# The first unit of weights in two halves by rows, the vectors issued by ScalarE, and constant products around the transposes of x

## The chip, the cores and the metric

The kernel runs on one core of one Trainium2 chip. The metric is the device time of one execution in microseconds (us). A core has five engines that run their own instruction streams and wait for each other by semaphores: TensorE (PE in the rows, its weight loads PEld), VectorE (DVE), ScalarE (ACT), GpSimd (POOL) and SyncE (SP). Any of SP, ACT and POOL can issue DMA transfers between the memory of the chip and the on-chip buffer; in the rows, issues stand as SPq, ACTq and POOLq.

## The reference, cut to what matters

```python
# x: (1, 256, 1024) float32; one layer
def hybrid_mixer(x, w_in, ...):
    proj = x @ w_in                        # (1024, 4616): q, k, v, z, b, a, sq, sk, sv, lru_x, lru_y
    (dn_q, dn_k, dn_v, dn_z, dn_b, dn_a, sb_q, sb_k, sb_v, lru_x, lru_y) = jnp.split(proj, IN_SPLITS, axis=-1)
    qkv = silu(causal_depthwise_conv(concat([dn_q, dn_k, dn_v]), dn_conv_w))
    beta = sigmoid(dn_b)
    g = -exp(dn_a_log) * softplus(dn_a + dn_dt_bias)
    # gated DeltaNet (o_a), stick-breaking attention (y_b), RG-LRU (y_c)
    gates = sigmoid(x @ w_merge + b_merge)
    merged = gates[0] * (y_a @ w_up_dn) + gates[1] * (y_b @ w_up_sb) + gates[2] * (y_c @ w_up_lru)
    return merged @ w_out

x = layer_norm(DEEPNORM_ALPHA * x + hybrid_mixer(...), ln1_g, ln1_b)
# router, top group, top 2 of its experts, 16 experts: (silu(x @ w1) * (x @ w3)) @ w2
x = layer_norm(DEEPNORM_ALPHA * x + grouped_moe(...), ln2_g, ln2_b)
```

All weights are float32. The change touches only the first microseconds: the load and transpose of x and the first products of `x @ w_in`.

## The kernel before, in words

**Arithmetic.** Every product of x with weights is made of three: both operands are split into a rounded part (hi, type fp32r) and the remainder (lo), and hi*hi, hi*lo and lo*hi are summed in PSUM. ACT makes the rounded part (a copy to fp32r), DVE or POOL the remainder (a subtraction), PE multiplies.

**Units.** The columns of `w_in` and `w_merge` are taken in 30 units of 256 columns, each 1024 x 256 float32 (1 MB). Partition p of the buffer holds rows 8p to 8p+7 of a unit, so a unit lies as 128 partitions x 2048 (eight rows, k = 0 to 7, of 256). x is transposed on PE to match: 16 transposes (8 values of k, two halves c of the 256 tokens), through the constant matrix `ident`, into banks 0 to 3 of PSUM, two k to a bank. A unit's products (`run_unit`) are: for each half j of its columns, for each k, w_hi with xh and w_hi with xl (32 products, `hi_products`, line 887), then w_lo with xh (16 products, `lo_products`, line 898). Raw units stand in four slots of the tile `ring`, rounded units in two slots of `w_hi`, remainders in four slots of `w_lo`; a load of unit n waits until unit n-4 has been used (`wait_used`, semaphore `unit_psum`).

**Queues at the start.** Each engine works down its list in order; a wait holds up all behind it.

- SP issues the two halves of x, unit 0, ten loads of small vectors into the rows of one tile (`load_vectors`, 121 rows of 512 bytes, line 412), unit 1, then `load_small` (line 415 on: `w_ba`, 8 columns of `w_in` for the gates b and a, in runs of 32 bytes; two vectors by head; the router's bias), units 2 and 3, and then each next unit when its slot is free.
- POOL makes the constants (`ident` first, then zeros and masks), and later the remainders of units 2 and on (line 566).
- ACT loads its function table, rounds x bank by bank (line 605, `xh`, four instructions of 128 x 512), waits for unit 0 and rounds it (line 599), waits for all four loads of `load_small`, rounds `w_ba`, rounds unit 1, issues four loads of the RG-LRU's blocks (line 616), and then goes on with units and activations.
- PE waits for `ident` and for each half of x, transposes, waits for all of xh and xl, runs unit 0, transposes the vectors' rows (behind `rows_in`), runs the 24 products of `w_ba` (line 934, behind `ba_split`), unit 1, a small transpose, units 2 to 4, and on.
- DVE makes xl bank by bank (line 1296), the remainders of unit 0 (line 1301), of `w_ba` and of unit 1, copies the transposed vectors (`cols`), and then runs the convolutions.

After the mixer (until some 345 us) come the router and the experts, whose weights (100 MB) SP issues into 19 places; the first ones wait for steps of the mixer, the rest for places that have been used.

Of the kernel before, what the change touches and what calls it, by code (L numbers as in the profile page):

```python
# [33 lines left out]
P = 128  # L34
# [53 lines left out]
def hybrid_layer(nc: bass.Bass, x, w_in, dn_conv_w, dn_a_log, dn_dt_bias, dn_norm_w, lru_conv_w,  # L88
# [3 lines left out]
    with ExitStack() as ctx:  # L92
# [3 lines left out]
        def sem(name):  # L96
            return ctx.enter_context(nc.semaphore(name))
# [162 lines left out]
        def bank(b):  # L260
            return ps[:, b, :]

        def heads(b):
            return bank(b).rearrange("p (h t) -> p h t", h=4)


        S = {n: sem(n) for n in """x_in_0 x_in_1 rows_in small_in bd_in bd_zeroed ln_in ln2_in out_stored consts
            xT_psum rows_psum ident_ready xh_ready xl_ready hi_ready lo_first lo_ready lo_out1 out_loaded ba_hi_ready ba_split
            cols_ready ba_psum ba_copied ba_tok
# [116 lines left out]
        def _(sp):  # L386
# [10 lines left out]

            def load_vectors():

                for first, n, src in ((C_DNW, 48, dn_conv_w[0].rearrange("w (c p) -> w c p", p=P)),  # L400
                                      (C_LW, 16, lru_conv_w[0].rearrange("w (c p) -> w c p", p=P)),
                                      (C_LCB, 4, lru_conv_b[0].rearrange("(c p) -> c p", p=P)),
                                      (C_BA, 4, lru_b_a[0].rearrange("(c p) -> c p", p=P)),
                                      (C_BX, 4, lru_b_x[0].rearrange("(c p) -> c p", p=P)),
                                      (C_LAM, 4, lru_lambda[0].rearrange("(c p) -> c p", p=P)),
                                      (C_BM, 24, b_merge[0].rearrange("(c p) -> c p", p=P)),
                                      (C_NW, 1, dn_norm_w),
                                      (C_LG, 8, ln1_g[0].rearrange("(c p) -> c p", p=P)),
                                      (C_LB, 8, ln1_b[0].rearrange("(c p) -> c p", p=P))):
                    if len(src.shape) == 3:  # L410
                        src = src.rearrange("w c p -> (w c) p")
                    sp.dma_start(rows[first:first + n, :], src).then_inc(S["rows_in"], 16)

            def load_small():
                sp.dma_start(w_ba[:], w_in[0, :, BA0:BA0 + 8].rearrange("(p k) n -> p k n", k=KD)
                              ).then_inc(S["small_in"], 16)
                sp.dma_start(heads4[:, 0, :], dn_a_log[0].partition_broadcast(P)).then_inc(S["small_in"], 16)
                sp.dma_start(heads4[:, 1, :], dn_dt_bias[0].partition_broadcast(P)).then_inc(S["small_in"], 16)
                sp.dma_start(b_rt[:], b_router.partition_broadcast(P)).then_inc(S["small_in"], 16)
# [22 lines left out]
            for n in range(UP0 + 5):  # L442
                if n >= RAW_SLOTS:
                    wait_used(sp, n - RAW_SLOTS)
                if n == 1:
                    load_vectors()
                if n == 2:
                    load_small()
                if n == 8:
                    load_router()  # L450
                load_dense(n)
            sp.wait_ge(S["yb_psum"], 1)
# [58 lines left out]
        def _(pool):  # L511
            step = in_order(pool, "pool_order")
            step(nc.gpsimd.memset(ident[:], 0.0))
            step(nc.gpsimd.affine_select(out=ident[:], in_=ident[:], compare_op=ALU.not_equal, fill=1.0,
                                         base=0, pattern=[[-1, P]], channel_multiplier=1), "ident_ready")
            step(nc.gpsimd.memset(tmp4[:, 3, :], 0.0), "bd_zeroed")
            nc.gpsimd.memset(ones[:], 1.0)
# [36 lines left out]
            for n, size in enumerate([1] + LEVELS):  # L554
# [3 lines left out]
                    channel_multiplier=-1)  # L558
            step(end, "consts")

# [30 lines left out]
        def _(act):  # L591
# [9 lines left out]


            for b in range(4):
                act.wait_ge(S["xT_psum"], b + 1)
                nc.scalar.activation(flat(xh[:, 2 * b:2 * b + 2, :]), bank(b), ACT.Copy
                                     ).then_inc(S["xh_ready"], 1)
            split_hi(0)
            act.wait_ge(S["small_in"], 16 * 4)
            nc.scalar.activation(ba_hi[:], w_ba[:], ACT.Copy).then_inc(S["ba_hi_ready"], 1)
            split_hi(1)  # L610

            act.wait_ge(S["bd_zeroed"], 1)
            for n, w in enumerate((lru_w_a, lru_w_x)):
# [28 lines left out]
            def silu(v):  # L642
# [10 lines left out]

            act.wait_ge(S["g_abs"], 1)
            step(nc.scalar.activation(beta.rearrange("p (c h) -> p c h", c=TC),
                                      bank(7)[:, 256:272].rearrange("p (c e) -> p c e", c=TC)[:, :, 0:4],
# [194 lines left out]
        def _(pe):  # L851
# [6 lines left out]

            pe.wait_ge(S["ident_ready"], 1)
            for c in range(TC):  # L860
                pe.wait_ge(S[f"x_in_{c}"], 16)
                for k in range(KD):
                    last = tr(bank(k // 2)[:, (k % 2) * T + c * P:(k % 2) * T + (c + 1) * P],
                              xin[:, c, k:D:KD])
                    if c == TC - 1 and k % 2:
                        last.then_inc(S["xT_psum"], 1)
            pe.wait_ge(S["xh_ready"], 4)
            pe.wait_ge(S["xl_ready"], 4)

# [21 lines left out]
            def lo_products(n, dst, w_cols, ks, x_hi, js):  # L891
# [8 lines left out]
                return last  # L900

            def run_unit(u, parts=(0, 1, 2, 3)):


                kind, _, c, n = unit(u)
                if u >= 3 and 0 in parts:
                    if u - 3 < CONV_UNITS:
                        pe.wait_ge(S["conv_done"], u - 2)
                    else:
                        pe.wait_ge(S["unit_read"], u - 2 - CONV_UNITS)  # L910
                dst = [bank(u % 3)[:, j * T:(j + 1) * T] for j in range(2)]
                if n is None:
                    pe.wait_ge(S["xc_ready"], 4)
                    pe.wait_ge(S["bd_in"], 16 * 4)
                    for j in range(2):
                        last = mm(dst[j], w_bd[:, 0 if kind == "ga" else 1, c + j, :], xc[:, c + j, :],
                                  start=True, stop=True)
                else:
                    for part in parts:
                        if part < 2:  # L920
                            hi_products(n, dst, (0, P), KD, xh, xl, (part,))
                        else:
                            last = lo_products(n, dst, (0, P), KD, xh, (part - 2,))
                if 3 in parts:
                    last.then_inc(S["unit_psum"], 1)

            run_unit(0)
            pe.wait_ge(S["rows_in"], 16 * 10)
# [16 lines left out]

            pe.wait_ge(S["consts"], 1)
            pe.wait_ge(S["g_ready"], 1)
# [339 lines left out]
        def _(dve):  # L1287
# [11 lines left out]
            for n in range(LO_FIRST):  # L1299
                dve.wait_ge(S["hi_ready"], n + 1)  # L1300
                tt(w_lo[:, n, :], raw_unit(n), w_hi[:, n, :].bitcast(F32), ALU.subtract
                   ).then_inc(S["lo_first"], 1)
                if n == 0:
# [31 lines left out]
            dve.wait_ge(S["ba_tok"], 1)  # L1335
            dve.wait_ge(S["small_in"], 16 * 4)
            tok8 = bank(7)[:, 256:272].rearrange("p (c e) -> p c e", c=TC)
# [406 lines left out]
```

## Time and profile before

| | us |
|---|---|
| median of 3 runs | 576.29 (576.2 to 576.31) |
| the profiled execution, its own time | 575.45 |
| its span, first to last instruction | 573.7 |

| engine | busy us (share of the span) |
|---|---|
| PE | 528.0 (92%) |
| DVE | 241.8 (42%) |
| ACT | 218.9 (38%) |
| POOL | 218.9 (38%) |

The mean granted clock of TensorE was 0.974 of full speed. A busy share is a mean over the whole span and says little about a stretch of 20 us; what the change touches is read from timelines and windows of the first 30 us. The profile comes from one execution. A matmul's end is modelled and overlaps the next, so the pace of a run of products is read from their starts.

### The profile page before, as it was taken

To read this page: it belongs to the slowest core of one execution; us is meant where nothing else is said; L and a number is where in the kernel's file an instruction comes from. 1 tells how busy PE (TensorE), PEld (TensorE's weight loads), DVE (VectorE), ACT (ScalarE), POOL (GpSimd) and SP (SyncE) were. 2 spreads that over 40 slices of the span, in tenths; PEclk is the share of its full clock that TensorE was granted. 3 is DMA by queue.
4 is the path that set the end of the run, shared out by engine and by line. 5 is a ranking of instruction groups with operands and counts; after the bars stand their busy time and mean duration, and the time that the engine had idled before them with its cause. 6 is when DMAs were issued, how large, how long until landed. Compare 5 with 4: busy or idle time off the path is not lost.

```text
span 573.7 us, 8366 instructions
## 1 busy us (share of the span) xinstructions
PE 528.0 (92%) x3413; PEld 389.9 (68%) x3413; DVE 241.8 (42%) x372; ACT 218.9 (38%) x266; POOL 218.9 (38%) x191
## 2 busy tenths in 40 slices
PE   4999999999999999999987957999999999999891
PEld 3999979999998998889986845334443543354230
DVE  3499526623221894254798477111220202021006
ACT  3353692443354756779973052011210201020002
POOL 7376797835436684557799500000000000000000
PEclk9999999999999999999998986999999999999996
DMA  8755643424242442432879659999999999999971
GB/s 238 228 176 140 182 132 112 147 77 144 75 132 89 147 147 79 142 122 100 294 269 403 280 217 367 422 422 421 421 421 421 421 419 423 420 420 423 420 316 73
DMA packets 55580, 147.79 MB, mean 258 GB/s; under 512 B 6269, under 2 KB 37110, under 8 KB 43254
## 3 DMA queue, kind: packets, MB, share of 16 engines
q1 hardware_dynamic: 54166, 145.94, 66.9%
q0 software_dynamic: 288, 1.05, 0.5%
q8 instruction: 27, 0.44, 0.3%
q10 hardware_dynamic: 1088, 0.26, 0.2%
q14 instruction: 11, 0.09, 0.0%
HBM read 146.19 MB, written 1.05 MB: 257 GB/s over the span
## 4 chain that ended last, share of the span: by engine, by line
PE 67%; POOL 5%; DMA 5%; DVE 4%; ACT 2%; issue 2%; SPq 0%; DVEq 0%; POOLq 0%; ACTq 0%
PE ps L1208 25%; PE ps L887 13%; PE ps L898 6%; DMA ring<-in_moe_w_dram 5%; POOL w_lo L566 4%; PE ps L1193 3%; PE ps L856 3%; PE ps L1233 2%; PE ps L1157 2%; PE ps L1017 2%; PE ps L1010 2%; PE ps L1165 1%; POOL out_lo L566 1%; ACT w_hi L599 1%; PE ps L1099 1%
## 5 line engine op out<-in xcount | busy, mean ns | idle before, releaser
L566 POOL TENSOR_TENSOR w_lo<-ring,w_hi 128x512 fp32r<-128x512 f32 x136 | 183.8, 1384 | 101.6 <-ACT w_hi L599 101.3
L887 PE MATMUL ps<-xh,w_hi 128*128 128x256 f32 x480 | 121.4, 292 | 6.1 <-ACT w_hi L599 4.1
L887 PE MATMUL ps<-xl,w_hi 128*128 128x256 f32 x480 | 117.7, 284 | 0.0
L887 PEld LDWEIGHTS ps<-xh,w_hi 128*128 128x128 f32 x480 | 92.6, 193 | 8.3 <-issue 4.9
L887 PEld LDWEIGHTS ps<-xl,w_hi 128*128 128x128 f32 x480 | 92.7, 193 | 0.5 <-issue 0.5
L1208 PE MATMUL ps<-ring,qk 128*64 128x512 f32 x328 | 80.9, 593 | 2.5 <-DMA ring<-in_moe_w_dram 2.5
L599 ACT ACTIVATE w_hi<-ring 128x2048 fp32r<-128x2048 f32 x36 | 68.9, 1915 | 25.6 <-PE ps L898 18.1
L898 PE MATMUL ps<-xh,w_lo 128*128 128x256 f32 x480 | 64.6, 285 | 0.0
L898 PEld LDWEIGHTS ps<-xh,w_lo 128*128 128x128 f32 x480 | 60.1, 191 | 0.5 <-POOL w_lo L566 0.2
L1208 PEld LDWEIGHTS ps<-ring,qk 128*64 128x64 f32 x328 | 26.1, 137 | 47.1 <-issue 46.7
L1679 DVE TENSOR_TENSOR yT<-yT,ps 128x512 f32<-128x512 f32 x8 | 5.5, 688 | 103.1 <-PE ps L1208 103.1
L1208 PE MATMUL ps<-ring,yT 128*64 128x512 f32 x160 | 42.9, 595 | 0.0
L1208 PE MATMUL ps<-dn,qk 128*64 128x512 f32 x104 | 39.1, 593 | 1.3 <-DMA tmp<-in_moe_w_dram 1.3
L1691 DVE SCALAR_TENSOR_TENSOR y_slot_lo<-ps,small,y_slot_hi 128x512 fp32r<-128x512 f32 x16 | 12.0, 751 | 57.0 <-ACT y_slot_hi L836 57.0
L836 ACT ACTIVATE y_slot_hi<-ps,small 128x512 fp32r<-128x512 f32 x16 | 11.0, 688 | 54.8 <-PE ps L1208 54.8
L829 ACT ACTIVATE yT<-ps 128x512 f32<-128x512 f32 x8 | 4.8, 599 | 65.9 <-PE ps L856 65.9
L1208 PEld LDWEIGHTS ps<-ring,yT 128*64 128x64 f32 x160 | 13.2, 137 | 21.3 <-issue 20.5
L1208 PEld LDWEIGHTS ps<-dn,qk 128*64 128x64 f32 x104 | 12.0, 137 | 22.0 <-issue 22.0
L1208 PE MATMUL ps<-tmp,qk 128*64 128x512 f32 x56 | 25.3, 594 | 0.0
L827 ACT ACTIVATE yT<-ps 128x512 f32<-128x512 f32 x8 | 4.8, 598 | 53.1 <-PE ps L1208 53.1
L887 PE MATMUL ps<-held,w_hi 128*128 128x256 f32 x96 | 23.6, 286 | 0.3 <-DVE y_lo L1529 0.3
L887 PE MATMUL ps<-y_lo,w_hi 128*128 128x256 f32 x96 | 23.3, 283 | 0.0
(324 smaller groups left out, 877.3 us busy)
## 6 DMA issues: line engine op xcount, KB each, us to landing
ring<-in_moe_w_dram SPq DMA_DIRECT2D x61, 1024.0 KB, 19.8
dn<-in_moe_w_dram SPq DMA_DIRECT2D x20, 1024.0 KB, 22.2
ring<-in_w_in_dram SPq DMA_DIRECT2D x18, 1024.0 KB, 5.8
ring<-in_w_merge_dram SPq DMA_DIRECT2D x12, 1024.0 KB, 5.5
tmp<-in_moe_w_dram SPq DMA_DIRECT2D x10, 1024.0 KB, 20.7
xin<-in_moe_w_dram SPq DMA_DIRECT2D x5, 1024.0 KB, 24.8
ring<-in_w_out_dram SPq DMA_DIRECT2D x4, 1024.0 KB, 8.6
ring<-in_w_up_dn_dram SPq DMA_DIRECT2D x2, 1024.0 KB, 5.0
```

Source lines behind the costliest of these rows:

```text
L566: last = nc.gpsimd.tensor_tensor(lo_place(n)[:, part], raw_unit(n)[:, part], hi_place(n)[:, part].bitcast(F32), ALU.subtract)
L599: nc.scalar.activation(hi_place(n), raw_unit(n), ACT.Copy).then_inc(S["hi_ready"], 1)
L856: return nc.tensor.transpose(dst, src, ident[0:k, 0:k])
L887: mm(dst[j], wh[:, k, o:o + P], rhs[:, k, :], start=(k == 0 and rhs is x_hi and j % 2 == 0), stop=False, skip_group_check=True)
L898: last = mm(dst[j], wl[:, k, o:o + P], x_hi[:, k, :], start=False, stop=(k == ks - 1), skip_group_check=True)
L1010: last = mm(heads(3 + 2 * c)[:, h, :], AT[:, c, h, :], M[:, c, h, :], start=True, stop=True)
L1017: last = mm(heads(4 + 2 * c)[:, h, :], MT[:, c, h, :], XS[:, c, h, :], start=True, stop=True)
L1157: mm(bank(MIX[2 * c + n]), part[:, k, :], wh[:, k, :], start=(kh == 0 and k == 0 and part is mh), stop=False, skip_group_check=True)
L1193: last = mm(bank(4 + q)[:, k * SET:(k + 1) * SET], part[:, c, 2 * q + k, :], pick_r[:, c, :], start=(k == 0 and c == 0 and part is x1h), s ...
L1208: last = mm(dst[e * SLOTS:(e + 1) * SLOTS, :], lhsT[:, half * steps + k, e * SLOTS:(e + 1) * SLOTS], w[:, k, n * 512:(n + 1) * 512], start ...
L1233: last = mm(bank(2 * c + half), pickT[:, i % 2, c * P:(c + 1) * P], part[:, half * 512:(half + 1) * 512], start=False, stop=False, skip_gr ...
L1691: stt(y_slot_lo[:, part], bank(6 + half), slot_gate[:, i % 2:i % 2 + 1], y_slot_hi[:, part].bitcast(F32), ALU.mult, ALU.subtract).then_inc ...
```

## The change

The load of unit 0 becomes two transfers: rows k = 0 to 3 of every partition, then k = 4 to 7, with a semaphore each (`first_loaded` for the first). ACT rounds each half when it has landed, and DVE takes each half's remainder. PE's products of unit 0 with w_hi are ordered by k instead of by column half (`first_hi_products`): a bank of x at a time, the first 16 behind the first half, the others behind the second, each also behind its bank of xl. The products with w_lo stay as they were.

`load_vectors` moves from SP, where it stood behind unit 0, to the head of ACT's list. `w_ba` has a semaphore of its own (`ba_in`) and is issued behind unit 1; the other three small loads are issued ahead of unit 4, behind the wait for unit 0's use. ACT waits for `ba_in` ahead of `w_ba`, and for the three small loads only at the gates' exponentials.

PE runs six products of `ident` with itself into bank 7 before it waits for x, and eight after the transposes. POOL's three signals for constants become one semaphore that counts to 3.

```diff
 (SP)
+            def load_first(half):
+                src = w_in[0, :, PIECES[0][1]:PIECES[0][1] + 256].rearrange("(p k) n -> p k n", k=KD)
+                part = slice(half * KD // 2, (half + 1) * KD // 2)
+                sp.dma_start(raw_unit(0).rearrange("p (k n) -> p k n", k=KD)[:, part, :], src[:, part, :]
+                             ).then_inc(unit_loaded[0] if half else S["first_loaded"], 16)
             def load_small():
-                sp.dma_start(w_ba[:], w_in[0, :, BA0:BA0 + 8].rearrange("(p k) n -> p k n", k=KD)
-                              ).then_inc(S["small_in"], 16)
...
-                if n == 1:
-                    load_vectors()
                 if n == 2:
+                    sp.dma_start(w_ba[:], w_in[0, :, BA0:BA0 + 8].rearrange("(p k) n -> p k n", k=KD)
+                                 ).then_inc(S["ba_in"], 16)
+                if n == 4:
                     load_small()
...
-                load_dense(n)
+                if n == 0:
+                    load_first(0)
+                    load_first(1)
+                else:
+                    load_dense(n)
 (ACT)
+            load_vectors()
             for b in range(4):
                 act.wait_ge(S["xT_psum"], b + 1)
                 nc.scalar.activation(flat(xh[:, 2 * b:2 * b + 2, :]), bank(b), ACT.Copy
                                      ).then_inc(S["xh_ready"], 1)
-            split_hi(0)
-            act.wait_ge(S["small_in"], 16 * 4)
+            for half in range(2):
+                act.wait_ge(unit_loaded[0] if half else S["first_loaded"], 16)
+                part = slice(half * UNIT // 2, (half + 1) * UNIT // 2)
+                nc.scalar.activation(hi_place(0)[:, part], raw_unit(0)[:, part], ACT.Copy
+                                     ).then_inc(S["hi_ready" if half else "xh_ready"], 1)
+            act.wait_ge(S["ba_in"], 16)
             nc.scalar.activation(ba_hi[:], w_ba[:], ACT.Copy).then_inc(S["ba_hi_ready"], 1)
             split_hi(1)
-            act.wait_ge(S["bd_zeroed"], 1)
+            act.wait_ge(S["constants"], 2)
...
             act.wait_ge(S["g_abs"], 1)
+            act.wait_ge(S["small_in"], 16 * 3)
 (PE)
-            pe.wait_ge(S["ident_ready"], 1)
+            pe.wait_ge(S["constants"], 1)
+            for _ in range(6):
+                mm(bank(7)[:, 0:P], ident[:], ident[:], start=True, stop=True)
...
-            pe.wait_ge(S["xh_ready"], 4)
-            pe.wait_ge(S["xl_ready"], 4)
+            for _ in range(8):
+                mm(bank(7)[:, 0:P], ident[:], ident[:], start=True, stop=True)
...
+            def first_hi_products():
+                wh = w_hi[:, 0, :].rearrange("p (k n) -> p k n", k=KD)
+                for half in range(2):
+                    if half:
+                        pe.wait_ge(S["hi_ready"], 1)
+                    else:
+                        pe.wait_ge(S["xh_ready"], 5)
+                    for b in (2 * half, 2 * half + 1):
+                        pe.wait_ge(S["xl_ready"], b + 1)
+                        for j in range(2):
+                            for k in (2 * b, 2 * b + 1):
+                                for rhs in (xh, xl):
+                                    mm(bank(0)[:, j * T:(j + 1) * T], wh[:, k, j * P:(j + 1) * P], rhs[:, k, :],
+                                       start=(k == 0 and j == 0 and rhs is xh), stop=False, skip_group_check=True)
...
-            run_unit(0)
+            first_hi_products()
+            run_unit(0, (2, 3))
 (DVE)
             for n in range(LO_FIRST):
-                dve.wait_ge(S["hi_ready"], n + 1)
-                tt(w_lo[:, n, :], raw_unit(n), w_hi[:, n, :].bitcast(F32), ALU.subtract
-                   ).then_inc(S["lo_first"], 1)
+                for half in range(2 if n == 0 else 1):
+                    part = slice(half * UNIT // 2, (half + 1) * UNIT // 2) if n == 0 else slice(0, UNIT)
+                    if n == 0 and half == 0:
+                        dve.wait_ge(S["xh_ready"], 5)
+                    else:
+                        dve.wait_ge(S["hi_ready"], n + 1)
+                    last = tt(w_lo[:, n, part], raw_unit(n)[:, part], w_hi[:, n, part].bitcast(F32), ALU.subtract)
+                last.then_inc(S["lo_first"], 1)
...
-            dve.wait_ge(S["small_in"], 16 * 4)
+            dve.wait_ge(S["small_in"], 16 * 3)
```

## Rows read from the trace of the kernel before

**Rows 1.** Windows: stretch, length, busy us (instructions) by engine, clock, DMA share, GB/s

```profile
15.00:40.00 25.00, 25.00 (x210) 24.23 (x209) 17.34 (x33) 9.92 (x10) 13.80 (x11) 1.00 0.68 206
...
352.00:557.00 205.00, 200.02 (x978) 83.81 (x978) 34.56 (x54) 28.36 (x49) 0.00 (x0) 1.00 1.00 415
```

**Rows 2.** Waits of PE, 14 to 345 us: total us, times, longest us

```profile
PE ps L898 <- POOL w_lo L566: 4.0, 3, 2.1
```

**Rows 3.** Timeline, 0 to 26 us: start us, us, engine, line, tiles [idle before <- releaser]

```profile
1.25 0.29 POOL L514 TENSOR_SCALAR_AFFINE_SELECT ident<-ident 128x128 f32<-128x128 f32 x1 [0.24 <-POOL ident L513]
...
4.43 3.65 PE L856 MATMUL ps<-ident,xin 128*128 128x128 f32 x16 [4.43 <-DMA xin<-in_x_dram]
...
6.84 2.06 ACT L605 ACTIVATE xh<-ps 128x512 fp32r<-128x512 f32 x4 [4.75 <-PE ps L856]
...
7.47 2.48 DVE L1296 TENSOR_TENSOR xl<-ps,xh 128x512 fp32r<-128x512 f32 x4 [7.47 <-ACT xh L605]
...
10.10 1.91 ACT L599 ACTIVATE w_hi<-ring 128x2048 fp32r<-128x2048 f32 x1 [1.20 <-DMA ring<-in_w_in_dram]
...
12.16 0.55 PE L887 MATMUL ps<-xh,w_hi 128*128 128x256 f32 x1 [4.08 <-ACT w_hi L599]
...
17.33 2.09 PE L898 MATMUL ps<-xh,w_lo 128*128 128x256 f32 x16
...
19.25 0.27 PE L856 MATMUL ps<-ident,rows 121*128 121x121 f32 x1
...
22.10 0.28 PE L887 MATMUL ps<-xh,w_hi 128*128 128x256 f32 x1
...
25.94 2.08 PE L898 MATMUL ps<-xh,w_lo 128*128 128x256 f32 x16
```

**Rows 4.** Windows of 0.2 us where the granted clock changes (columns as in Rows 1)

```profile
11.40:11.60 0.20, 0.00 (x0) 0.00 (x0) 0.00 (x0) 0.20 (x1) 0.07 (x1) 1.00 1.05 374
11.60:11.80 0.20, 0.00 (x0) 0.00 (x0) 0.00 (x0) 0.20 (x1) 0.00 (x0) 0.50 1.14 361
...
15.00:15.20 0.20, 0.20 (x4) 0.20 (x3) 0.00 (x0) 0.20 (x1) 0.00 (x0) 0.96 1.10 353
```

**Rows 5.** Groups by line and form: busy us, mean ns of one | idle before

```profile
L856 PE MATMUL ps<-ident,vc 128*128 128x128 f32 x16 | 2.1, 272 | 0.0
```

**Rows 6.** Windows of the start; the last column is the GB/s moved (as Rows 1)

```profile
0.00:7.00 7.00, 2.57 (x12) 2.60 (x13) 0.00 (x0) 1.44 (x2) 5.97 (x25) 1.00 0.68 227
0.00:9.00 9.00, 3.65 (x16) 3.28 (x16) 1.53 (x3) 3.35 (x5) 7.89 (x32) 1.00 0.73 240
12.00:14.00 2.00, 1.84 (x8) 1.87 (x9) 1.95 (x1) 0.01 (x1) 0.00 (x0) 0.50 0.76 96
```

**Rows 7.** Timeline, 0 to 16 us: the table load and the DMA issues

```profile
0.81 1.28 ACT L605 ACT_TABLE_LOAD   x1 [0.81 <-PEq L1731]
...
2.42 0.64 SPq L412 DMA_DIRECT2D rows<-in_dn_conv_w_dram  x1
...
6.57 0.29 SPq L412 DMA_DIRECT2D rows<-in_ln_b_dram  x1
...
7.50 0.67 SPq L415 DMA_DIRECT2D w_ba<-in_w_in_dram  x1
8.21 2.40 SPq L417 DMA_DIRECT2D heads<-in_dn_a_log_dram  x1
...
11.74 28.77 SPq L440 DMA_DIRECT2D ring<-in_w_in_dram  x6
...
15.79 1.48 ACTq L616 DMA_DIRECT2D tmp<-in_lru_w_x_dram  x2
```

**Rows 8.** DMA issues around 7.5 us: KB, us from issue to landing

```profile
w_ba<-in_w_in_dram SPq DMA_DIRECT2D x1, 32.0 KB, 5.5
```

**Rows 9.** Timelines of ACT and DVE: the steps behind the small loads

```profile
14.33 0.26 ACT L609 ACTIVATE ba_hi<-w_ba 128x64 fp32r<-128x64 f32 x1 [2.32 <-DMA b_rt<-in_b_router_dram]
...
28.33 0.17 DVE L1338 TENSOR_TENSOR small<-ps,heads 128x8 f32<-128x8 f32 x1 [4.34 <-PE ps L856]
```

More of the change, by code:

```diff
@@ L264, in heads @@
             return bank(b).rearrange("p (h t) -> p h t", h=4)
-        S = {n: sem(n) for n in """x_in_0 x_in_1 rows_in small_in bd_in bd_zeroed ln_in ln2_in out_stored consts
-            xT_psum rows_psum ident_ready xh_ready xl_ready hi_ready lo_first lo_ready lo_out1 out_loaded ba_hi_ready ba_split
+        S = {n: sem(n) for n in """x_in_0 x_in_1 rows_in ba_in first_loaded small_in bd_in ln_in ln2_in out_stored constants
+            xT_psum rows_psum xh_ready xl_ready hi_ready lo_first lo_ready lo_out1 out_loaded ba_hi_ready ba_split
             cols_ready ba_psum ba_copied ba_tok
@@ L396, in load_half @@
                              ).then_inc(place_loaded[n % PLACES], 16)
[L398 to L412, printed above, removed]
+            def load_first(half):
[3 more added lines that the diff above has]
+                             ).then_inc(unit_loaded[0] if half else S["first_loaded"], 16)
             def load_small():
-                sp.dma_start(w_ba[:], w_in[0, :, BA0:BA0 + 8].rearrange("(p k) n -> p k n", k=KD)
-                              ).then_inc(S["small_in"], 16)
                 sp.dma_start(heads4[:, 0, :], dn_a_log[0].partition_broadcast(P)).then_inc(S["small_in"], 16)
@@ L514, in _ @@
             step(nc.gpsimd.affine_select(out=ident[:], in_=ident[:], compare_op=ALU.not_equal, fill=1.0,
-                                         base=0, pattern=[[-1, P]], channel_multiplier=1), "ident_ready")
-            step(nc.gpsimd.memset(tmp4[:, 3, :], 0.0), "bd_zeroed")
+                                         base=0, pattern=[[-1, P]], channel_multiplier=1), "constants")
+            step(nc.gpsimd.memset(tmp4[:, 3, :], 0.0), "constants")
             nc.gpsimd.memset(ones[:], 1.0)
@@ L558, in _ @@
                     channel_multiplier=-1)
-            step(end, "consts")
+            step(end, "constants")
             def split_lo(n):
@@ L600, in split_hi, with load_vectors @@
                                      ).then_inc(S["hi_ready"], 1)
+            def load_vectors():
+                for first, n, src in ((C_DNW, 48, dn_conv_w[0].rearrange("w (c p) -> w c p", p=P)),
+                                      (C_LW, 16, lru_conv_w[0].rearrange("w (c p) -> w c p", p=P)),
+                                      (C_LCB, 4, lru_conv_b[0].rearrange("(c p) -> c p", p=P)),
+                                      (C_BA, 4, lru_b_a[0].rearrange("(c p) -> c p", p=P)),
+                                      (C_BX, 4, lru_b_x[0].rearrange("(c p) -> c p", p=P)),
+                                      (C_LAM, 4, lru_lambda[0].rearrange("(c p) -> c p", p=P)),
+                                      (C_BM, 24, b_merge[0].rearrange("(c p) -> c p", p=P)),
+                                      (C_NW, 1, dn_norm_w),
+                                      (C_LG, 8, ln1_g[0].rearrange("(c p) -> c p", p=P)),
+                                      (C_LB, 8, ln1_b[0].rearrange("(c p) -> c p", p=P))):
+                    if len(src.shape) == 3:
+                        src = src.rearrange("w c p -> (w c) p")
+                    act.dma_start(rows[first:first + n, :], src).then_inc(S["rows_in"], 16)
+            load_vectors()
             for b in range(4):
```

2 lines of the change are left out of this document (1 added, 1 removed).

## The prediction

> **What bounds the kernel now.** I read the windows first, to see which engine fills which stretch. From 15 to 40 us PE is busy for 25.00 of 25.00 us; from 352 to 557 us the DMA engines are at a share of 1.00 and move 415 GB/s [rows 1]. So PE's stream bounds the beginning, and the expert weights bound the last third. Next I read PE's waits between 14 and 345 us, to see whether something with a clock of its own sits in the way. The causes are splits on POOL (the largest group of three: 4.0 us) and steps of DVE or ACT, and no load [rows 2]. All of these start from PE's own results, and each later load is issued after a unit has been used, an expert load after the mixer has reached a given point. Whatever moves the first units moves all of it, the loads included. That is why I count a gain at the start one for one at the end.
>
> Then the timeline of the start, instruction by instruction [rows 3]. PE transposes x from 4.43 to 8.08, ACT rounds it (xh, 6.84 to 8.90), and PE then has nothing until 12.16. ACT waits for the first unit's weights until 10.10 and takes 1.91 us to round them. The 32 products with w_hi run from 12.16 to 17.33, which is 5.17 us; the same 32 of the next unit take 3.84 (22.10 to 25.94). The windows say why: the granted clock is 1.00 up to 11.6 and 0.50 from there, 3.5 us after the last transpose ended, and 0.96 from 15.0, 2.9 us after the first product began [rows 4]. So 5.17 - 3.84 = 1.33 us are paid for the lower level (1.2 instead of 2.4 GHz). The column's 1.00 is not to be trusted for the first microseconds: the 16 transposes of x take 3.65 us (0.228 each), 16 of the same shape later take 2.1 (0.13 each) [rows 3, 5], so x was transposed at the lower level too.
>
> **The change, part by part.**
>
> *The first half of the weights.* x and the unit are 1049 KB each, the vectors 61 KB. By 9.0 us 9.0 x 240 = 2160 KB had moved, just the sum of the three; the unit was landed at 10.1, 1.1 later. By 7.0 us 7.0 x 227 = 1589 KB had moved, and x with half the unit is 1573 [rows 3, 6]. So the first half is there at about 7.0 + 1.1 = 8.1, the second at 10.1 as now. ACT is busy with xh until 8.90, so the half is in time, with 0.8 us to spare. Rounding a half: 512 columns take 2.06 / 4 = 0.515, 2048 take 1.91, so each 512 more cost 0.465 and 1024 cost 0.98 [rows 3]. ACT ends the first half at 8.90 + 0.98 = 9.88; PE starts 0.15 behind it as now (12.01 to 12.16), at 10.03 in place of 12.16: **-2.13**. The second half is rounded from 10.1 to 11.1, while PE is busy with the first 16 products until 11.95, so it costs nothing unless it lands after 10.9. DVE's two remainders take at most 2 x 2.48 / 4 = 1.24 each: the first follows xl at 9.95, the second ends at 12.4; PE needs them at 13.87 [rows 3]. The second instruction on ACT and on DVE costs some 0.05, hidden there.
>
> *The constant products.* Six run before x: 6 x 0.228 = 1.4 us from 1.54 on, when POOL has made ident, over by 2.9, with x at 4.43 [rows 3]. Eight follow the transposes: 8 x 0.228 = 1.8, from 8.08 to 9.9, 0.13 before PE is wanted. Their cover is this idle time; if the weights came sooner they would cost up to 0.8 (1.8 less the 1.04 that the same eight take at 0.13). No such product stands in the trace of before; the transpose of the same shape is the nearest row, at 0.13 and 0.228. They leave PE no gap between transposes and products, so the clock, which before rose 2.9 us after the products began and fell 3.5 us after the transposes ended [rows 4], should be up by 10.03 and stay up: **-1.33**, with 0 as the other end.
>
> *The vectors.* Ten issues leave SP, where they take from 2.42 to 6.86 = 4.44 us, and go to ACT ahead of its first table load [rows 7]. On ACT they start at 0.81 and at SP's price end at 5.25; the load (1.28) ends at 6.53, and xh is wanted at 6.84: hidden with 0.3 us left. Bounds: at the cheapest issue shown (0.29) 2.9 us and nothing lost; at ACT's own issues (1.48 for two, 0.74 each, of larger transfers) 7.4, ending at 8.2, so xh starts at 9.5 and 2.65 us are lost. I take SP's, which are the same transfers. PE reads the rows only behind unit 0, long after they land.
>
> Where the vectors lie in the queue changes too: they were behind the unit on SP's queue, now they are on another. Ahead of x they would hold it by 61 KB at 240 GB/s = 0.25 to, at the slowest stretch (96 GB/s), 0.64 us [rows 6]; off its path they cost 0. I take 0 and keep 0.64. The Trainium skill, "DMA: Bandwidth & Descriptors", section "Issuing engines are not separate DMA queues", speaks against this part: transfers issued by different engines run on the same 16 DMA engines and interleave, and another issuer saves only issue time. By it the vectors share the time in which x lands; that outcome is the third rival.
>
> *What moves past what on SP.* Units 1, 2 and 3 are issued right behind unit 0, with w_ba among them and no longer any vectors or small loads, on the same queue. w_ba now follows unit 1 directly, as its bytes did before (issue 7.50 and 5.5 to landing, 13.0) [rows 7, 8]; the queue was full all that time, so I leave it at 13.0. ACT's wait for it stands ahead of rounding unit 1; it now waits for w_ba alone, no longer for the three small loads, the last of which held it until 14.33 [rows 9]. ba_hi is ready by 13.3 and PE wants ba_lo at 15.8; unit 1 is rounded by 15.2 and wanted at 18.6. The three small loads (8.21 to 11.74 = 3.5 us of SP [rows 7]) go behind unit 0's use, at 15.8, and ahead of unit 4's load, which is issued at 19.3; if it took as long as unit 0 from the start of the record (10.1) it would be there at 29.4, and ACT wants it when unit 2 is used, at 18.6 + 2 x 5.76 = 30.1. DVE wants the small loads at 28.33 - 3.46 = 24.9 [rows 9]; issued by 19.3, with the 5.5 of w_ba they are there at 24.8. That is no room at the worst, but the queue is then nearly empty, and DVE's idle 4.34 ahead of that step ends with PE, not with them. ACT's wait for them follows DVE's own, and so is free. POOL's order is unchanged.
>
> *Sum.* -2.13 - 1.33 = **-3.46 us**: unit 0's products end at 10.03 + 3.84 + 1.92 = 15.79 in place of 19.25. The profiled execution took 575.45 (573.7 span and 1.75 around it), giving 571.99; the median of the runs is 0.84 higher, 576.29, and I forecast 576.29 - 3.46 = **572.8**. What is late next is PE itself.
>
> **The rivals.**
> 1. *The clock is not held.* It falls in a gap that I don't see, or comes up late, and the first products again cost 5.17. For it: the record of the clock's first 11 us is unreliable. Against it: work from 4.43 on with no gap over 0.15. -2.13: 574.2.
> 2. *ACT is late.* At 0.74 an issue xh starts 2.65 later: -0.8; half way, -2.1. For it: the issues on ACT that the trace has cost 0.74. Against it: each moves 64 KB, more than all the vectors together. At its full price 575.5.
> 3. *The vectors hold up x*, by 0.25 to 0.64: 573.1 to 573.5.
> 4. *The early products bring the clock up before x.* The transposes shorten from 3.65 to about 2.1, but ACT is free at 6.53 at the earliest by the sum above, and the first half lands at 8.1: 0.3 to 0.8 more. 572.3.
> 5. *Nothing arrives at the end.* The expert stream is at its full rate from 352 on; if its start hung on something other than the mixer's steps, the gain would be waited out there: 576.3. Against it: every expert load has a wait on the mixer ahead of it.
> 6. *Slower: ACT stuck on the issues.* One issue on SP took 2.40 us, where the first and the last of the vectors took 0.64 and 0.29, while much was queued [rows 7]. If queued weights stop ACT's issues in this way, ten at 0.74 and one more stall of 2.40 end at 10.6; the table load ends at 11.9, xh starts 5.0 late: +1.6, 577.9. It decides from xh starting after 6.84 + 3.46 = 10.3, that is, issues ending after 9.0. Against it: in before the stall was on SP's own queue, behind 1024 short packets of w_ba, and ACT's queue holds 61 KB.
>
> **How the numbers follow.** Forecast 0.42; rival 1 0.13, rival 2 0.12, rival 3 0.10, rival 4 0.08, rival 5 0.08, rival 6 0.07. A difference of 0.2% (1.15 us) is about what a measurement of this kernel can tell from no change. Faster: forecast, 1, 3, 4 and half of 2 = 0.79. Same: the other half of 2 and rival 5 = 0.14. Slower: rival 6 = 0.07. The range runs from rival 4's far end (572.8 - 0.8 = 572.0, less 0.2 for what small waits may shift) to rival 2's at 575.5; it leaves out rivals 5 and 6, 0.15.
>
> **What would show each step.** PE's first product with w_hi at about 10.0, ACT's two halves of 0.98 from 8.9 and 10.1: the first part. Start-to-start of those products 0.12 throughout and no 0.50 in the clock column: the second. ACT's first table load starting near 5.3, and no later than 5.6: the vectors. First transpose at 4.4: rival 3 is out. Unit 0's last product near 15.8, the rows' transpose right behind it, and PE full until 40: the gain has passed the first units; the expert stream beginning 3.5 us sooner: it has arrived. Wrong it would be made by xh starting after 7.2, by PE idle for w_ba before 18, or by a longer wait in the mixer that takes the gain back.

## The result and the profile after

| | before | after |
|---|---|---|
| median of 6 runs, us | 576.25 (575.07 to 577.62) | 572.18 (571.23 to 572.66) |
| the profiled execution, its own time | 575.45 | 572.30 |
| its span | 573.7 | 570.6 |

The ratio of the runs is 0.9922, with a 95% interval from 0.9909 to 0.9934: 4.5 us of 576.25, between 3.8 and 5.2. The medians differ by 4.07. The forecast was 3.46 (572.8). So the direction was right and the gain larger than forecast; by the ratio the time is 571.8, the very edge of the range (571.8 to 575.5).

The timeline of the changed kernel's start, all engines (start us, us, engine, line):

```profile
0.81 0.42 ACTq L611 DMA_DIRECT2D rows<-in_dn_conv_w_dram  x1
...
1.59 2.93 PE L879 MATMUL ps<-ident 128*128 128x128 f32 x12 [1.59 <-POOL ident L508]
...
3.45 2.58 SPq L435 DMA_DIRECT2D w_ba<-in_w_in_dram  x1
...
4.40 2.69 PE L873 MATMUL ps<-ident,xin 128*128 128x128 f32 x16
...
4.49 0.35 ACTq L611 DMA_DIRECT2D rows<-in_ln_b_dram  x1
...
4.87 1.28 ACT L616 ACT_TABLE_LOAD   x1 [4.87 <-issue]
...
6.46 2.06 ACT L616 ACTIVATE xh<-ps 128x512 fp32r<-128x512 f32 x4 [0.31 <-PE ps L873]
...
6.92 1.95 PE L888 MATMUL ps<-ident 128*128 128x128 f32 x16
...
8.39 2.03 ACT L622 ACTIVATE w_hi<-ring 128x1024 fp32r<-128x1024 f32 x2
...
9.52 0.38 PE L935 MATMUL ps<-xh,w_hi 128*128 128x256 f32 x1 [0.64 <-ACT w_hi L622]
...
12.82 0.26 ACT L625 ACTIVATE ba_hi<-w_ba 128x64 fp32r<-128x64 f32 x1 [2.41 <-DMA w_ba<-in_w_in_dram]
...
13.45 2.09 PE L918 MATMUL ps<-xh,w_lo 128*128 128x256 f32 x16
...
15.37 0.27 PE L873 MATMUL ps<-ident,rows 121*128 121x121 f32 x1
...
17.92 6.79 SPq L429 DMA_DIRECT2D ring<-in_w_in_dram  x2
...
24.44 0.17 DVE L1381 TENSOR_TENSOR small<-ps,heads 128x8 f32<-128x8 f32 x1 [2.90 <-PE ps L873]
```

Unit 0 ends at 15.37 in place of 19.25 [rows 3]: 3.88 us sooner, in two parts. The first product starts at 9.52 in place of 12.16 (2.64), and the 32 products with w_hi take 13.45 - 9.52 = 3.93 in place of 5.17 (1.24). The transposes of x took 2.69, not 3.65. The windows (columns as in Rows 1):

```profile
0.00:9.00 9.00, 7.29 (x44) 6.92 (x44) 1.91 (x4) 3.82 (x6) 7.89 (x32) 1.00 0.81 275
...
15.00:40.00 25.00, 25.00 (x211) 24.23 (x210) 20.81 (x40) 10.96 (x11) 16.97 (x14) 1.00 0.72 203
...
306.00:309.00 3.00, 3.00 (x9) 2.35 (x8) 2.97 (x2) 0.00 (x0) 2.92 (x3) 0.55 1.00 418
...
352.00:557.00 205.00, 200.53 (x972) 82.38 (x971) 32.52 (x52) 27.71 (x47) 0.00 (x0) 1.00 0.99 410
```

PE is again full from 15 to 40 [rows 1]. From the transpose of the rows to the first product with w_out the two traces take 290.21 and 290.24 us: the 3.88 arrive there whole. Then 1.0 is lost in this pair. From that product to DVE's first step on the sums it takes 14.61 before,

```profile
309.46 0.50 PE L1157 MATMUL ps<-out_hi,xh 128*128 128x512 f32 x1 [0.94 <-DVE xl L1539]
...
324.07 0.69 DVE L1552 SCALAR_TENSOR_TENSOR dn<-xin,ps 128x512 f32<-128x512 f32 x1 [5.19 <-PE ps L1165]
```

and 15.62 after:

```profile
305.61 0.50 PE L1194 MATMUL ps<-out_hi,xh 128*128 128x512 f32 x1 [2.36 <-DVE xl L1582]
...
321.23 0.69 DVE L1595 SCALAR_TENSOR_TENSOR dn<-xin,ps 128x512 f32<-128x512 f32 x1 [6.24 <-PE ps L1202]
```

The granted clock falls to 0.5 once more near 306 us. Before the change it is up again ahead of 309.46: the products there only take longer while PE has to wait for xl anyway (0.94 of waiting is left, where the changed kernel has 2.36). After the change the fall lies over the products with w_out, which set the end. So one pair of traces shows 3.1 us where the runs show more than 4. The experiments had two things to settle: which part of the change brings what, and why the runs show more.

### The profile page after: what moved, and what is told of

It reads as the page before. It is cut to its first block, busy times and chain, and to the rows that moved or that the text cites. A ratio compares the mean times of both kernels' runs of the same rounds, so it can differ in the third digit from the quotient of the medians.

```text
span 570.6 us, 8426 instructions
## 1 busy us (share of the span) xinstructions
PE 530.6 (93%) x3441; PEld 392.5 (69%) x3441; DVE 241.8 (42%) x373; ACT 218.8 (38%) x267; POOL 220.3 (39%) x191
## 4 chain that ended last, share of the span: by engine, by line
PE 67%; DVE 9%; DMA 5%; issue 2%; ACT 2%; DVEq 0%; ACTq 0%
PE ps L1245 25%; PE ps L907 13%; PE ps L918 7%; DMA ring<-in_moe_w_dram 5%; PE ps L1230 3%; PE ps L1194 3%; PE ps L873 3%; PE ps L1270 2%; PE ps L1054 2%; PE ps L1047 2%; PE ps L1202 1%; DVE dn L1551 1%; PE ps L1136 1%; DVE qk L1531 1%; PE ps L1145 1%
## 5 line engine op out<-in xcount | busy, mean ns | idle before, releaser
L907 PE MATMUL ps<-xh,w_hi 128*128 128x256 f32 x464 | 116.3, 290 | 2.0 <-DVE vc L1361 1.0
L907 PE MATMUL ps<-xl,w_hi 128*128 128x256 f32 x464 | 112.7, 283 | 0.0
L907 PEld LDWEIGHTS ps<-xh,w_hi 128*128 128x128 f32 x464 | 88.6, 191 | 3.9 <-DVE vc L1361 1.2
L907 PEld LDWEIGHTS ps<-xl,w_hi 128*128 128x128 f32 x464 | 88.8, 191 | 0.5 <-issue 0.5
L593 ACT ACTIVATE w_hi<-ring 128x2048 fp32r<-128x2048 f32 x35 | 67.0, 1914 | 22.3 <-PE ps L918 15.0
```

What stands on the lines that cost most here:

```text
L593: nc.scalar.activation(hi_place(n), raw_unit(n), ACT.Copy).then_inc(S["hi_ready"], 1)
L907: mm(dst[j], wh[:, k, o:o + P], rhs[:, k, :], start=(k == 0 and rhs is x_hi and j % 2 == 0), stop=False, skip_group_check=True)
```

## The experiments

Medians are in us. Each batch shared its runs of the kernel before; what is compared directly ran on one chip.

| kernel | median | before beside it | ratio (95%) |
|---|---|---|---|
| changed, again | 571.73 | 576.77 | 0.9913 (0.9897 to 0.9930) |
| without the six | 572.08 | 576.77 | 0.9916 (0.9898 to 0.9934) |
| without the eight | 573.10 | 576.77 | 0.9945 (0.9928 to 0.9962) |
| without any constant products | 573.83 | 576.77 | 0.9956 (0.9940 to 0.9972) |
| before, with constant products | 574.70 | 575.74 | 0.9977 (0.9966 to 0.9988) |
| unit 0 whole | 575.00 | 575.74 | 0.9988 (0.9973 to 1.0003) |
| vectors on SP | 571.71 | 575.74 | 0.9922 (0.9905 to 0.9939) |
| two later gaps filled | 571.68 | 575.74 | 0.9917 (0.9901 to 0.9933) |
| vectors issued twice | 577.98 | 576.30 | 1.0030 (1.0016 to 1.0044) |
| changed, third time | 572.11 | 576.27 | 0.9930 (0.9915 to 0.9945) |
| two later gaps filled, again | 571.00 | 576.27 | 0.9913 (0.9898 to 0.9928) |
| four later gaps filled | 570.63 | 576.27 | 0.9911 (0.9897 to 0.9926) |

**The changed kernel again.** No edit.

> The changed kernel as it is, to set the size of the gain. Theory (the gain is what the start saves): unit 0's last product ends 3.9 us sooner than before, 0.4 more than was forecast, because the transposes of x ran at the higher level; a second term is not in the change at all: the clock's dip of 3.4 us near 305 us falls in some executions on products whose time is hidden and in others on products that set the end, which is worth up to 1.0 us either way. So the ratio to the kernel before lies between 0.992 and 0.995, and its interval is wide. Rival (there is a further gain behind the first units): the shift between the two traces grows between 20 and 300 us.

The ratio is 0.9913, 5.0 us by the medians: more than the theory's 0.992 to 0.995, though the interval reaches it. The vectors' rows were transposed at 15.09, and the stretch to the first product with w_out took 290.16, so nothing grows between 20 and 305 us. The rival is out; that the start alone gives 3.9 became doubtful.

**Without the six products ahead of x.**

```diff
-            for _ in range(6):
-                mm(bank(7)[:, 0:P], ident[:], ident[:], start=True, stop=True)
```

> The changed kernel without the six constant products ahead of x. Theory (they bring the clock up before x): the 16 transposes take 3.6 us in place of 2.7, xh starts at 6.8 in place of 6.5, and PE's first product with w_hi starts at 9.9 in place of 9.5: 0.4 us slower than the changed kernel. Rival (the clock's level at the transposes has nothing to do with them): transposes at 2.7 and no change.

Timeline of PE in this kernel:

```profile
4.35 3.65 PE L873 MATMUL ps<-ident,xin 128*128 128x128 f32 x16 [4.35 <-DMA xin<-in_x_dram]
7.80 2.79 PE L886 MATMUL ps<-ident 128*128 128x128 f32 x16
10.35 0.36 PE L933 MATMUL ps<-xh,w_hi 128*128 128x256 f32 x1
```

The transposes are back at 3.65, as the theory said. In this execution the eight products behind them, begun at the lower level, even ended after the weights were ready, so that the first product came at 10.35. By the runs it is 0.35 slower than the changed kernel; the intervals overlap, so the runs alone don't show it.

**Without the eight products behind the transposes.**

```diff
-            for _ in range(8):
-                mm(bank(7)[:, 0:P], ident[:], ident[:], start=True, stop=True)
```

> The changed kernel without the eight constant products behind the transposes. Theory (the idle time they fill, 7.0 to 9.5, is shorter than the 3.5 us after which the clock fell in the trace of before): the 32 products still take 3.9 us, no change against the changed kernel. Rival (they are what holds the clock): the products start at the lower level, 5.1 us for the 32, 1.2 us slower than the changed kernel.

In the profiled execution the theory holds: 32 products from 9.51 to 13.57 (4.06 us), with 2.68 us of idle time ahead of them and no fall of the clock. By the runs it does not: the median is 1.4 above the changed kernel's, and the six times lie in two groups, three between 572.2 and 572.5 and three between 573.7 and 574.2. All six lie at or above the slowest time of the changed kernel (572.24). That the eight products are needed in some executions and not in others would explain the two groups, but no trace shows an execution of the slower one.

**Without any constant products.** Both loops left out: the halves and the moved loads alone.

> The changed kernel without any constant products. Theory: transposes at 3.6 us and first product at 9.9 as without the six; the idle time from 8.1 to 9.9 is short, so the 32 products take 3.9 us: 0.4 us slower than the changed kernel, 3.5 faster than before. Rival (without constant products the clock is not up): 32 products in 5.1 us, 1.6 slower than the changed kernel.

The windows of this kernel, and two lines of PE's timeline:

```profile
11.00:12.00 1.00, 1.00 (x8) 1.00 (x7) 1.00 (x1) 0.00 (x0) 1.00 (x2) 0.56 1.26 216
12.00:14.00 2.00, 2.00 (x11) 2.00 (x11) 0.40 (x2) 0.63 (x2) 1.26 (x5) 0.50 1.10 334
14.00:15.00 1.00, 1.00 (x9) 1.00 (x8) 0.00 (x0) 1.00 (x1) 0.00 (x0) 0.74 1.07 331
```

```profile
9.79 0.39 PE L931 MATMUL ps<-xh,w_hi 128*128 128x256 f32 x1 [1.89 <-ACT w_hi L622]
...
15.21 2.08 PE L914 MATMUL ps<-xh,w_lo 128*128 128x256 f32 x16
```

The rival is right: the first product starts at 9.79, but the clock falls in the midst of the products, between 11 and 12 us, with only 1.89 us of idle time behind it; the 32 take 5.42. By the medians it is 2.1 us slower than the changed kernel and 2.9 faster than before; by the ratio (0.9956) it is 2.5 faster.

**The kernel before with constant products alone**, six ahead of x and twenty behind the transposes (the same two loops in the old kernel).

> The kernel before with constant products alone: six ahead of x, twenty behind the transposes (enough to last until the first unit is rounded). It measures the clock's part by itself. Theory (the lower level at unit 0's products costs more in most executions than the 1.33 us of the one profiled execution, since the point at which the clock rises drifts against the kernel): first product still at 12.1, the 32 products in 3.9 us, and 1.3 to 2.5 us faster than before by the runs. Rival (it costs 1.3 in every execution): 1.3 faster, no more. Second rival (constant products are no gain without the halves): no change.

```profile
4.31 1.23 PE L856 MATMUL ps<-ident,xin 128*128 128x128 f32 x8
5.98 1.16 PE L856 MATMUL ps<-ident,xin 128*128 128x128 f32 x8 [0.44 <-DMA xin<-in_x_dram]
...
11.76 0.36 PE L891 MATMUL ps<-xh,w_hi 128*128 128x256 f32 x1
...
15.66 2.09 PE L902 MATMUL ps<-xh,w_lo 128*128 128x256 f32 x16
```

The 32 products take 3.90 and the ratio is 0.9977, 1.3 us with an interval from 0.7 to 2.0: the clock is worth something by itself, but the interval holds 1.3 and most of the theory's 1.3 to 2.5, so these runs can't decide between the theory and the first rival. The first product came at 11.76, not at 12.1: unit 0 landed sooner in this execution, and ACT rounded it from 9.70 (10.10 in the first profile of before). In this execution all transposes ran at the higher level, and PE even waited for the second half of x.

**Unit 0 whole**: the changed kernel with one load, one rounding and the old order (`load_dense(0)`, `split_hi(0)`, `run_unit(0)`).

> The changed kernel with unit 0 in one load, one rounding and the old order of products. Theory: the unit lands at about 10.1, is rounded until 12.0, first product near 12.1 in place of 9.4, so 2.6 us slower than the changed kernel by the place; PE is idle from 8.9 to 12.1, so the clock falls in some executions, which adds 0 to 2. Rival (the halves gain nothing since the second half holds the products anyway): the same as the changed kernel.

```profile
12.04 0.55 PE L899 MATMUL ps<-xh,w_hi 128*128 128x256 f32 x1 [3.16 <-ACT w_hi L589]
...
17.23 2.09 PE L910 MATMUL ps<-xh,w_lo 128*128 128x256 f32 x16
```

As the theory said: first product at 12.04, and 5.19 us for the 32, since the clock fell in the idle 3.16 (its column is 0.77 from 11 to 12 us and 0.50 from there). It is 3.3 slower than the kernel beside it that keeps the halves (571.71), and 0.7 faster than before with an interval that reaches no change. This kernel keeps the moved vectors and small loads and the constant products, so the moves by themselves bring no more than that; the small loads were not moved alone.

**The vectors on SP**, between the halves and unit 1 (`load_vectors` back in SP's list).

> The changed kernel with the vectors' ten issues back on SP, behind the first unit's halves. Theory (they hide on either engine: xh waited for PE and not for the table load in the changed kernel): the table load starts at 0.8, xh at 6.2 to 6.5 as in the changed kernel, unit 1 is issued 4 us later but wanted only at 18: no change against the changed kernel. Rival (on ACT's queue the vectors hold up x or the first half): x or the first half lands 0.2 to 0.6 sooner here, and the kernel is faster by that.

```profile
0.81 1.28 ACT L617 ACT_TABLE_LOAD   x1 [0.81 <-PEq L1775]
6.19 2.06 ACT L617 ACTIVATE xh<-ps 128x512 fp32r<-128x512 f32 x4 [4.09 <-PE ps L874]
8.12 2.02 ACT L623 ACTIVATE w_hi<-ring 128x1024 fp32r<-128x1024 f32 x2
```

The table load is early again, xh starts at 6.19, as in the second profile of the changed kernel, and the ratio is 0.9922: no difference that the runs can tell. Moving the vectors brings nothing and costs nothing.

**The vectors issued twice**, the second time into another tile that is free until then:

```diff
-            load_vectors()
+            load_vectors(rows)
+            load_vectors(cols)
```

> The changed kernel with the vectors' ten loads issued twice by ACT (the second time into another tile), so that ACT is 4 us late: a measure of the slower rival. Theory (it decides from the last issue's end, at 9.0): the issues end at 8.9 in place of 4.8, the table load at 10.2, xh starts at 10.2 in place of 6.5 and the first product at 13.3 in place of 9.5; that is 3.8 us slower than the changed kernel, and up to 2 more where the clock falls in the longer gap: within 1 us of the kernel before. Rival (ACT issues the second ten faster or the table load is hidden): xh starts before 8 and the loss is under 1.5 us.

```profile
8.37 0.33 ACTq L611 DMA_DIRECT2D cols<-in_ln_b_dram  x1
8.73 1.28 ACT L617 ACT_TABLE_LOAD   x1 [8.73 <-issue]
10.02 2.06 ACT L617 ACTIVATE xh<-ps 128x512 fp32r<-128x512 f32 x4
...
13.08 0.39 PE L936 MATMUL ps<-xh,w_hi 128*128 128x256 f32 x1 [3.82 <-ACT w_hi L623]
...
13.54 0.29 PE L936 MATMUL ps<-xl,w_hi 128*128 128x256 f32 x1
13.66 0.39 PE L936 MATMUL ps<-xh,w_hi 128*128 128x256 f32 x1
13.84 0.42 PE L936 MATMUL ps<-xl,w_hi 128*128 128x256 f32 x1
...
18.52 2.09 PE L919 MATMUL ps<-xh,w_lo 128*128 128x256 f32 x16
```

The chain is what the slower rival described: issues, table load, xh at 10.02, first product at 13.08. The kernel is 1.7 us slower than before by the medians, where "within 1 us" was expected. The 32 products took 5.44. They began with the clock up, 0.12 apart, and it fell at the fifth, 0.6 us behind the gap of 3.82; the prediction's rival 6 had not counted that.

**The kernel before, three more executions.** No edit.

> The kernel before once more, for a second profiled execution. Theory (where the clock rises and falls drifts against the kernel): the first product starts at 12.1 again, but the 32 products of unit 0 take another time than 5.17 us, up to about 7 where the clock is down for all of them, and the dip near 305 us falls on other instructions. Rival (the first profile is typical): 5.2 us and the dip over the same products.

> The kernel before, a third profiled execution; expected as for the second: by the theory the 32 products take between 3.9 and 7 us, by the rival 5.2.

> The kernel before, a fourth profiled execution; expected as for the second: by the theory the 32 products take between 3.9 and 7 us, by the rival 5.2.

| execution | first product | 32 products | rows' transpose | w_out to DVE | own time |
|---|---|---|---|---|---|
| first profile | 12.16 | 5.17 | 19.25 | 14.61 | 575.45 |
| second | 12.04 | 5.45 | 19.41 | 14.60 | 575.31 |
| third | 11.84 | 5.72 | 19.49 | 15.50 | 576.31 |
| fourth | 12.08 | 6.07 | 20.07 | 15.70 | 577.19 |

Timeline and windows of the fourth:

```profile
12.08 0.55 PE L887 MATMUL ps<-xh,w_hi 128*128 128x256 f32 x1 [3.95 <-ACT w_hi L599]
12.43 0.41 PE L887 MATMUL ps<-xl,w_hi 128*128 128x256 f32 x1
12.65 0.41 PE L887 MATMUL ps<-xh,w_hi 128*128 128x256 f32 x1
...
18.15 2.09 PE L898 MATMUL ps<-xh,w_lo 128*128 128x256 f32 x16
```

```profile
12.00:14.00 2.00, 1.92 (x9) 1.95 (x10) 2.00 (x1) 0.00 (x0) 0.00 (x0) 1.00 1.13 197
14.00:16.00 2.00, 2.00 (x11) 2.00 (x11) 0.49 (x2) 1.38 (x2) 0.00 (x0) 1.00 1.05 333
```

The theory holds: the first profile was the cheapest of four. The products take 5.17 to 6.07, on average 5.60; the changed kernel takes 3.93 in all three of its profiles. And the stretch with the later dip takes 14.6, or 15.5 to 15.7 where the dip reaches the products with w_out.

**Two later gaps filled**: nine constant products ahead of the last up projection's remainder and nine ahead of the products with w_out, on the changed kernel.

```diff
+                if i == N_UPS - 1:
+                    for _ in range(9):
+                        mm(bank(6)[:, 0:P], ident[:], ident[:], start=True, stop=True)
                 lo_products(UP0 + i, ...)
...
+                if kh == 0:
+                    for _ in range(9):
+                        mm(bank(6)[:, 0:P], ident[:], ident[:], start=True, stop=True)
                 pe.wait_ge(S["merged_split"], kh + 1)
```

> The changed kernel with nine more constant products ahead of the last remainder of the up projection and nine ahead of the products with w_out, where PE idles for 2.1 and 2.4 us near 300 and 304 us. Theory (the dip of the clock near 306 us comes from these two gaps, and falls on products that set the end): no 0.5 in the clock column between 300 and 312 us, and 0.5 to 1.2 us faster than the changed kernel, with less spread between runs. Rival (the dip is hidden behind POOL and DVE): the dip is gone and the time is the same.

The dip is gone and the stretch took 14.58, but the median (571.68) was that of the kernel with the vectors on SP beside it (571.71). The changed kernel itself had not run on that chip, and in this profile x landed late (first product at 10.04), so it was measured again beside it:

> The changed kernel again, as the yardstick on the same chip for the two that follow. Theory: 4.0 to 5.0 us faster than before; the products with w_out, from the first of them to DVE's first step on their sums, take 15.3 to 15.6 us with the clock's dip over them.

> The changed kernel with the two idle gaps near 300 us filled, measured again, beside it. Theory (the dip sets the end by 1.0 us): 14.6 us for the same stretch, and 0.7 to 1.0 us faster than the changed kernel by the runs. Rival (what the stretch gives is given back in the expert stage, which waits for its loads): 14.6 us for the stretch, no change by the runs.

Windows and DVE's first step on the sums, first of the changed kernel, then of the filled one:

```profile
300.00:312.00 12.00, 8.55 (x37) 7.04 (x38) 9.48 (x5) 5.31 (x4) 11.84 (x8) 0.86 1.01 423
```

```profile
321.26 0.69 DVE L1595 SCALAR_TENSOR_TENSOR dn<-xin,ps 128x512 f32<-128x512 f32 x1 [6.24 <-PE ps L1202]
```

```profile
300.00:312.00 12.00, 11.24 (x67) 9.43 (x66) 9.40 (x5) 5.21 (x4) 11.84 (x8) 1.00 1.02 423
```

```profile
319.86 0.69 DVE L1601 SCALAR_TENSOR_TENSOR dn<-xin,ps 128x512 f32<-128x512 f32 x1 [5.18 <-PE ps L1208]
```

Here, beside the changed kernel, the theory holds: 14.60 in place of 15.64 for the stretch, and 571.00 in place of 572.11, 1.1 us. The ratios' intervals to before overlap, but the slowest of the filled kernel's six times but one (571.07) lies below the fastest of the other (571.17). What the filling gives at the end rests on this pair alone.

**Four later gaps filled**: also 24 products ahead of the router's mask and ten ahead of the split of x, into banks that are free there.

> As the one before, and with 24 constant products ahead of the wait for the router's mask and ten ahead of the wait for the split of x, so that PE idles nowhere between 299 and 348 us. Theory (the expert stage is bound by its loads, so that a higher clock at its first products is hidden): no 0.5 in the clock column between 335 and 350, no change by the runs against the kernel without these. Rival (the lower clock at the first products of the expert stage sets the end): up to 1.5 us faster.

```profile
335.00:351.00 16.00, 13.94 (x110) 12.03 (x110) 14.79 (x41) 7.49 (x11) 0.00 (x0) 1.00 0.96 403
```

The clock stays up (1.00 in place of 0.57), and the rest of the span behind DVE's first step takes 248.56 us in place of 249.34. By the runs it is 0.4 us below the kernel with two gaps filled, which these runs can't separate. It has the lowest median of all: 570.63, 5.6 below the kernel before on that chip.

## Why the prediction was right and where it fell short

**The place: -2.13 forecast, -2.6 measured.** The first half was there when ACT wanted it: ACT went from xh to both halves without a pause (8.39 to 10.42). DVE's remainders and the second half were hidden, and PE started 0.1 behind the first half. The step that failed is xh's start, which the sum left at 6.84: it counted on the higher clock only from 10.03 and kept the transposes at 3.65, although its own rival 4, at 0.08, said otherwise. In three profiles of the changed kernel the transposes took 2.50 to 2.83, xh started at 6.19 to 6.52, and the first product came at 9.44 on average in place of the forecast 10.03. ACT was free in time, since the vectors' ten issues took 4.03 where SP's 4.44 had been taken. With 12.03 as the average of the four profiles of before, the place is worth 2.59, 0.46 more than forecast. The run without the six bears out the mechanism in its trace (3.65 again, xh at 6.76); by the runs its 0.35 can't be told from no change.

**The clock: -1.33 forecast, "with 0 as the other end"; -1.24 in the first pair of profiles, -1.67 on average.** The mechanism was right, and this is the second term that was too small, by 0.34. The price of one execution was taken for that of all, and bounded on one side only. The average of the four profiles of before is 5.60, and 5.60 - 3.93 = 1.67. The sign that it could be more was in the sum: the median lay 0.84 above the profiled execution, and that was carried over as a constant, though part of it (5.60 - 5.17 = 0.43) was the very cost that the change takes away. That the clock "fell 3.5 us after the transposes ended" is also a reading of that one execution: in the other three the column shows no fall there, and the products began at the lower level all the same.

**The sum.** By the four profiles of before and the three of the changed kernel the start gives 2.59 + 1.67 = 4.26 in place of 3.46. The later dip, which the forecast did not have, takes 15.62 - 15.10 = 0.52 back on average, and the rest is 0.2 shorter; the mean spans differ by 574.3 - 570.4, some 4.0 before rounding. That the forecast missed the medians' difference (4.07) by only 0.6 is thus partly luck: two terms too small by 0.8 together, and a loss of 0.5 that it had not seen. The medians of the runs differ by 4.07, 5.04 and 4.16. What makes the second of these larger is not settled.

**The constant products** were priced from a transpose (0.228 and 0.13 each); they took 2.93 / 6 = 0.49 and 1.95 / 8 = 0.24, twice that, with two records for each. The six ended at 4.52, just as x landed, and the eight 0.64 ahead of the first product, so the error cost nothing. Their cover was thinner than stated.

**Right:** w_ba landed in time (12.82, forecast 13.0), and the transpose of the vectors' rows, the gates' products and unit 1 followed without a pause; DVE's step on the small loads still waited for PE (24.44); the shift passed the mixer whole. Rival 5 is out: behind DVE's first step on the sums the span took 249.63 before and 249.37 after, so what had arrived there stayed to the end. Rival 3 is out: x was first transposed at 4.40 in place of 4.43, and by the run with the vectors on SP. So the rule that transfers of several engines interleave on the same 16 DMA engines (the Trainium skill, "DMA: Bandwidth & Descriptors", section "Issuing engines are not separate DMA queues") has no visible price here: by the end of the ninth microsecond 9.0 x 275 = 2475 KB had moved in place of 2160. What that section of the Trainium skill adds, that another issuer saves only issue time, agrees with the run with the vectors on SP, by which it saved nothing that counts (571.71).

**Rival 6** was right in its chain and wrong in its point: "slower" was to begin with xh after 10.3, but at 10.02 the kernel was already 1.7 us slower, since behind the gap that opens the clock fell too.

**Rivals 1 and 2** did not occur; the run without constant products shows that rival 1's price was real without them (5.42 for the 32).

## What to carry to other kernels

A cost that depends on when TensorE's clock rises and falls isn't known from one profile: here it ranged from 1.24 to 2.14 us for the same instructions, and a distance between the profiled execution and the median of the runs may be part of what a change removes. Work that gets operands to the engine sooner and work that keeps its clock up belong together: the halves with the moved loads gave 2.5 us and the constant products alone 1.3, and halves without constant products lost 1.5 at the clock. Issues on an engine off the path are free only until its next needed instruction: four more microseconds of them turned a gain of 4 into a loss of 1.7.

## What the runs showed of the hardware that was not expected

- The granted clock's column can read 1.00 at the lower level. In the fourth profile of before it does so from 12 to 16 us, while the products start 0.21 us apart (12.43, 12.65); with the clock up they start 0.12 apart. At the beginning of an execution the level is to be read from the starts.
- The clock can fall while PE is at work: without constant products it fell between 11 and 12 us, with products running since 9.79. And between 301 and 309 us it fell in all 14 profiles without filled gaps, and in none of the three with the two gaps filled. In nine of the 14 it fell during the products that follow an idle stretch of 2.1 us, in the other five only behind the next stretch, of 2.4 us.
- A product of two float32 matrices of 128 x 128 leaves two records and takes 0.49 us at the lower and 0.24 at the higher level, twice a transpose of the same shape.
